# A hybrid decoder trunk on one core: the layer loop written out, and the expert-pass loops of TensorE and VectorE entered for one pass and ended by a count read inside the body

**Profile.** One profiled execution on the slowest core, in us unless ns is written; L12 is line 12 of the kernel. 1 busy time (PEld: TensorE's weight loads), 2 busy tenths in 40 slices (PEclk: granted clock), 3 DMA queues, 4 the chain that ended last, 5 costly groups with the idle time before them and its releaser, 6 DMA issues.

```text
span 1474.5 us, 18333 instructions
## 1 busy us (share of the span) xinstructions
PE 1372.8 (93%) x6608; PEld 793.0 (54%) x6608; DVE 430.0 (29%) x1090; ACT 412.4 (28%) x672; POOL 337.3 (23%) x152
## 2 busy tenths in 40 slices
PE   6999999899999999999978988998999999999997
PEld 5777777644444444433466876885444444444433
DVE  4455343421211211211155544344121121121111
ACT  3545464411111111111154555542111111111111
POOL 3675558300000000000046654781000000000000
PEclk9898999999999999999979999999999999999999
DMA  5435338879999999999933443496999999999995
GB/s 188 168 132 211 115 115 318 366 304 426 427 428 427 427 429 427 427 428 428 394 127 118 169 172 114 177 376 246 422 427 427 429 428 426 427 427 428 427 429 233
DMA packets 73358, 479.75 MB, mean 325 GB/s; under 512 B 11952, under 2 KB 17072, under 8 KB 48432
## 3 DMA queue, kind: packets, MB, share of 16 engines
q1 hardware_dynamic: 72544, 477.86, 79.0%
q10 hardware_dynamic: 720, 0.63, 0.2%
HBM read 477.42 MB, written 1.05 MB: 325 GB/s over the span
## 4 chain that ended last, share of the span: by engine, by line
PE 68%; DMA 17%; DVE 6%; ACT 4%; issue 3%; DVEq 2%; SPq 0%; ACTq 0%
PE bank L959 22%; DMA ring<-w_e_up 16%; PE bank L1000 13%; PE bank L708 7%; PE bank L710 7%; PE bank L709 7%; PE bank L1014 4%; PE bank L927 2%; PE bank L812 1%; ACT qkv L1173 1%; DVE y_lo L1686 1%; PE bank L980 1%; DMA ring<-w_in 1%; PE bank L781 1%; ACT y_hi L1246 1%
## 5 line engine op out<-in xcount | busy, mean ns | idle before, releaser
L1261 POOL TENSOR_TENSOR w_lo<-ring,w_hi 128x1024 fp32r<-128x1024 f32 (+1 forms) x144 | 327.7, 2298 | 653.8 <-ACT w_hi L1078 653.4
L959 PE MATMUL bank<-ring,units 128*64 128x512 f32 x2048 | 458.4, 600 | 19.3 <-DMA ring<-w_e_up 16.0
L959 PEld LDWEIGHTS bank<-ring,units 128*64 128x64 f32 x2048 | 146.5, 138 | 282.0 <-issue 270.6
L1000 PE MATMUL bank<-ring,qkv 128*64 128x512 f32 x1024 | 226.8, 594 | 4.1
L708 PE MATMUL bank<-w_hi,h_hi 128*128 128x512 f32 (+1 forms) x448 | 184.2, 411 | 1.9 <-ACT gates L1134 1.9
L709 PE MATMUL bank<-w_lo,h_hi 128*128 128x512 f32 (+1 forms) x448 | 178.8, 399 | 0.0
L710 PE MATMUL bank<-w_hi,h_lo 128*128 128x512 f32 (+1 forms) x448 | 178.5, 399 | 0.0
L1078 ACT ACTIVATE w_hi<-ring 128x1024 fp32r<-128x1024 f32 (+1 forms) x144 | 143.6, 1013 | 77.6 <-PE bank L710 65.6
L1000 PEld LDWEIGHTS bank<-ring,qkv 128*64 128x64 f32 x1024 | 84.7, 137 | 125.6 <-issue 124.9
L1238 ACT ACT_TABLE_LOAD x32 | 41.1, 1283 | 305.7 <-PE bank L959 305.7
L1686 DVE TENSOR_TENSOR y_lo<-bank,y_hi 128x512 fp32r<-128x512 f32 x64 | 44.3, 692 | 212.6 <-ACT y_hi L1244 179.6
(11 more groups left out here) (196 smaller groups left out, 1229.5 us busy)
## 6 DMA issues: line engine op xcount, KB each, us to landing
ring<-w_e_up SPq DMA_DIRECT2D x64, 2048.0 KB, 26.1
ring<-w_e_gate SPq DMA_DIRECT2D x64, 2048.0 KB, 25.9
ring<-w_e_down SPq DMA_DIRECT2D x62, 2048.0 KB, 25.2
ring<-w_in SPq DMA_DIRECT2D x24, 2048.0 KB, 7.8
ring<-w_out SPq DMA_DIRECT2D x4, 2048.0 KB, 9.0
ring<-w_in SPq DMA_DIRECT2D x4, 1024.0 KB, 6.5
ring<-w_proj_c SPq DMA_DIRECT2D x4, 1024.0 KB, 7.3
ring<-w_e_down SPq DMA_DIRECT2D x4, 1024.0 KB, 39.0
```

What stands on the lines that cost most here:

```text
L959: mm = nc.tensor.matmul(bank[4 + m][SLOTS * e:SLOTS * e + SLOTS, :], units[:, unit(q, u, c), SLOTS * e:SLOTS * e + SLOTS], slab(j, 2 * m + ...
L1000: mm = nc.tensor.matmul(bank[7 - h][SLOTS * e:SLOTS * e + SLOTS, :], hidT[:, c, SLOTS * e:SLOTS * e + SLOTS], slab(j, 4 + e)[:, D * c + W ...
L1261: nc.gpsimd.tensor_tensor(w_lo[:, n % QBUFS, 0:w], ring[slot_of(n // 4)][:, w * (n % 4):w * (n % 4) + w], w_hi[:, n % QBUFS, 0:w].bitcast( ...
```

**Timings so far.**

| | before |
|---|---|
| time, median of 3 (lowest to highest) | 1477.34 us (1473.49 to 1478.3) |
| the profiled execution: its own time, span | 1476.32 us, 1474.5 us |
| TensorE busy, weight loads busy | 1372.8 us (93%), 793.0 us (54%) |
| VectorE, ScalarE, GpSimd busy | 430.0, 412.4, 337.3 us |
| moved by DMA | 479.75 MB, mean 325 GB/s |
| first matmul of the expert passes (L927) | 291.70 and 1018.65 us |
| 400 to 700 us | DMA at 427 GB/s, TensorE busy 289.76 us |
| 740 to 750 us | TensorE busy 0.84 us |

**Task.**

```python
D_MODEL, SEQ, DEPTH = 1024, 256, 2
N_GROUPS, EXPERTS_PER_GROUP, EXPERT_TOPK, D_EXPERT = 4, 8, 2, 512

for l in range(DEPTH):
    # one projection to 6728 columns, MoBA + indexer-selected + differential attention,
    # three gated branches, w_out
    x = mixer_sublayer(x, cos, sin, l, ...)
    hn = rms_norm(x, norm_ffn[l]).reshape(b * s, d)
    x = x + hier_moe(hn, ...).reshape(b, s, d)

def hier_moe(xn, w_group, b_group, w_router, b_router, w_e_gate, w_e_up, w_e_down):
    g_logits = xf @ w_group + b_group
    g_prob = softmax(g_logits);  _, g_idx = top_k(g_logits, 1)
    e_logits = (xf @ w_router + b_router).reshape(n, N_GROUPS, EXPERTS_PER_GROUP)
    e_top, e_idx = top_k(e_logits of the group, EXPERT_TOPK)
    weights = g_w[:, None] * softmax(e_top)
    # for each token and each of its 2 experts e:
    hid = silu(xi @ w_e_gate[e]) * (xi @ w_e_up[e])
    out[token] += weight * (hid @ w_e_down[e])
```

**Change tried.** The layer loop is a Python loop, so that each layer's instructions are written out, and the layer is a constant. TensorE and VectorE enter the pass loop with a register that holds 1; `npass` is loaded into it inside the body: on TensorE behind the down products of pair 14 of 16, on VectorE after the first four gathers have been taken out. VectorE computes `npass` there too (`passes_needed`), in every pass, and signals `routed` once a pass; the other engines say when they have read it (`npass_read`, `npass_read_pe`). What was at the end of VectorE's pass (ranks less 64, picks of quads 0 and 1, weights of pair 0) stands at its top, with the experts' weights (`expert_weights`), and the first pass goes through it as well. The rank is made in one step, `(rank + 65) * chosen`, from which the top of the pass subtracts 64, and is compared with 1 to 64. Constants in `row` are moved for this.

```diff
@@ -285,7 +285,7 @@
         row = sb("row", [P, 72])
-        iota64, limits = row[:, 0:64], row[:, 64:67]
+        iota64, iota_one, limits = row[:, 0:64], row[:, 1:65], row[:, 65:68]
         lamc = sb("lamc", [P, DEPTH, 2])
@@ -552,7 +554,7 @@
-            with sp.Fori(0, DEPTH) as L:
+            for L in range(DEPTH):
                 p0 = count_of(sp, passes)
@@ -656,8 +658,9 @@
                 load_pass(p0)
-                wait_apart(sp, routed, L + 1)
+                wait_apart(sp, routed, p0 + 1)
                 n = sp.value_load(npass[0:1, 0:1], min_val=1, max_val=4)
+                sp.sem_inc(npass_read, 1)
                 with sp.If(n > 1):
@@ -930,7 +933,7 @@
-                    pe.wait_ge(pick_ready, 2 * L + PICKS * now + 1)
+                    pe.wait_ge(pick_ready, PICKS * now + 1)
                     gather(0, 7, 0)
@@ -967,7 +970,7 @@
                                 pe.wait_ge(xgT_ready, GATHERS * now + 2 * j + 4)
-                            pe.wait_ge(pair_w_ready, L + PAIRS * now + j + 1)
+                            pe.wait_ge(pair_w_ready, PAIRS * now + j + 1)
                             for t in range(NT):
@@ -1024,17 +1027,20 @@
                             next_quad(now, j)
+                        if j == PAIRS - 2:
+
+                            wait_apart(pe, routed, now + 1)
+                            pe.reg_mov(n_pass, pe.value_load(npass[0:1, 0:1], min_val=1, max_val=4))
+                            pe.sem_inc(npass_read_pe, 1)
                         if j + 1 < PAIRS:
                             gate_and_up(now, j + 1)
                         scatter(now, j)
-                one_pass(0)
-                wait_apart(pe, routed, L + 1)
-                n_pass = pe.value_load(npass[0:1, 0:1], min_val=1, max_val=4)
-                with pe.If(n_pass > 1):
-                    with pe.Fori(1, n_pass) as ps:
-                        one_pass(ps)
+                n_pass = pe.alloc_register(f"n_pass_pe{L}")
+                pe.reg_mov(n_pass, 1)
+                with pe.Fori(0, n_pass) as ps:
+                    one_pass(ps)
                 pe.reg_add(passes, passes, n_pass)
@@ -1227,8 +1233,9 @@
-                wait_apart(act, routed, L + 1)
+                wait_apart(act, routed, p0 + 1)
                 n_pass = act.value_load(npass[0:1, 0:1], min_val=1, max_val=4)
+                act.sem_inc(npass_read, 1)
                 with act.Fori(0, n_pass) as ps:
@@ -1508,8 +1515,8 @@
                             dve.drain()
-                            v.tensor_tensor(nlam[:, :], nlam[:, :], lamc[:, bass.ds(L, 1), 0:1].rearrange("q a b -> q (a b)"), ALU.subtract)
-                            v.tensor_tensor(subln[:, :], subln[:, :], lamc[:, bass.ds(L, 1), 1:2].rearrange("q a b -> q (a b)").broadcast_to([P, CV]), ALU.mult)
+                            v.tensor_tensor(nlam[:, :], nlam[:, :], lamc[:, L, 0:1], ALU.subtract)
+                            v.tensor_tensor(subln[:, :], subln[:, :], lamc[:, L, 1:2].broadcast_to([P, CV]), ALU.mult)
                             dve.drain()
@@ -1599,23 +1606,15 @@
                 dve.wait_ge(rank_mm, L + 1)
-                v.tensor_scalar(rank[:, :, 0:NE], bank[5][:, 0:NT * NE].rearrange("q (t e) -> q t e", t=NT), 1.0, None, ALU.add)
+
+                v.scalar_tensor_tensor(out=rank[:, :, 0:NE], in0=bank[5][:, 0:NT * NE].rearrange("q (t e) -> q t e", t=NT), scalar=float(SLOTS + 1),
+                                       in1=chosen[:, :, :], op0=ALU.add, op1=ALU.mult)
                 v.tensor_reduce(count[:, :], bank[5][:, 2 * NE:4 * NE].rearrange("q (t e) -> q e t", t=NT), AX.X, ALU.add)
                 dve.drain()
-                v.tensor_reduce(cmax[:, :], count[:, :], AX.X, ALU.max)
-                v.tensor_tensor(rank[:, :, 0:NE], rank[:, :, 0:NE], chosen[:, :, :], ALU.mult)
-                dve.drain()
-
-                v.tensor_tensor(over[:, :], limits, cmax[:, 0:1].broadcast_to([P, 3]), ALU.is_lt)
-                v.tensor_scalar(rank[:, :, 0:NE], rank[:, :, 0:NE], 1.0, None, ALU.subtract)
-                dve.drain()
-                v.tensor_reduce(npf[:, :], over[:, :], AX.X, ALU.add)
-                dve.drain()
-                v.tensor_scalar(npass[:, :], npf[:, :], 1.0, None, ALU.add).then_inc(routed, 1)
                 def slots_of(q, i):
                     shape = [P, NT, 4, SLOTS]
-                    v.tensor_tensor(pick_of[i][:, :, :, :].rearrange("q t u (e s) -> q t (u e) s", e=2), iota64.unsqueeze(1).unsqueeze(1).broadcast_to(shape),
+                    v.tensor_tensor(pick_of[i][:, :, :, :].rearrange("q t u (e s) -> q t (u e) s", e=2), iota_one.unsqueeze(1).unsqueeze(1).broadcast_to(shape),
                                     rank[:, :, bass.ds(4 * q, 4)].unsqueeze(3).broadcast_to(shape), ALU.is_equal).then_inc(pick_ready, 1)
@@ -1623,31 +1622,35 @@
-                slots_of(0, 0)
-
-                dve.wait_ge(gexp_ready, L + 1)
-                v.tensor_reduce(gsum[:, :], gexp[:, :, :], AX.X, ALU.add)
-                dve.wait_ge(eexp_ready, L + 1)
-                v.tensor_scalar(edif[:, :], eexp[:, :], 1.0, None, ALU.add)
-                dve.drain()
-                v.tensor_tensor(gsum[:, :], gsum[:, :], edif[:, :], ALU.mult)
-                dve.drain()
-                v.reciprocal(ew[:, :, 0], gsum[:, :])
-                dve.drain()
-                v.tensor_tensor(ew[:, :, 1], ew[:, :, 0], eexp[:, :], ALU.mult)
-                dve.drain()
-                for oh, k in ((oh1, 0), (oh2, 1)):
-                    v.tensor_tensor(oh[:, :, :], oh[:, :, :], ew[:, :, k:k + 1].broadcast_to([P, NT, NE]), ALU.mult)
-                dve.drain()
-                v.tensor_tensor(wt[:, :, 0:NE], oh1[:, :, :], oh2[:, :, :], ALU.add)
-                v.tensor_copy(pair_w[:, :, 2:3], rstd[:, :].unsqueeze(2))
-                dve.drain()
-                weights_of(0)
-                slots_of(1, 1)
-                wait_apart(dve, routed, L + 1)
-
-                dve.sem_inc(smalls_free, 1)
-                n_pass = dve.value_load(npass[0:1, 0:1], min_val=1, max_val=4)
+                def passes_needed():
+
+                    v.tensor_reduce(cmax[:, :], count[:, :], AX.X, ALU.max)
+                    dve.drain()
+                    v.tensor_tensor(over[:, :], limits, cmax[:, 0:1].broadcast_to([P, 3]), ALU.is_lt)
+                    dve.drain()
+                    v.tensor_reduce(npf[:, :], over[:, :], AX.X, ALU.add)
+                    dve.drain()
+                    v.tensor_scalar(npass[:, :], npf[:, :], 1.0, None, ALU.add).then_inc(routed, 1)
+
+                def expert_weights():
+
+                    dve.wait_ge(gexp_ready, L + 1)
+                    v.tensor_reduce(gsum[:, :], gexp[:, :, :], AX.X, ALU.add)
+                    dve.wait_ge(eexp_ready, L + 1)
+                    v.tensor_scalar(edif[:, :], eexp[:, :], 1.0, None, ALU.add)
+                    dve.drain()
+                    v.tensor_tensor(gsum[:, :], gsum[:, :], edif[:, :], ALU.mult)
+                    dve.drain()
+                    v.reciprocal(ew[:, :, 0], gsum[:, :])
+                    dve.drain()
+                    v.tensor_tensor(ew[:, :, 1], ew[:, :, 0], eexp[:, :], ALU.mult)
+                    dve.drain()
+                    v.tensor_tensor(elm[:, :, :], oh1[:, :, :], ew[:, :, 0:1].broadcast_to([P, NT, NE]), ALU.mult)
+                    v.tensor_tensor(wt[:, :, 0:NE], oh2[:, :, :], ew[:, :, 1:2].broadcast_to([P, NT, NE]), ALU.mult)
+                    dve.drain()
+                    v.tensor_tensor(wt[:, :, 0:NE], wt[:, :, 0:NE], elm[:, :, :], ALU.add)
+                    v.tensor_copy(pair_w[:, :, 2:3], rstd[:, :].unsqueeze(2))
+                    dve.drain()
@@ -1694,20 +1697,28 @@
+                dve.sem_inc(smalls_free, 1)
+                n_pass = dve.alloc_register(f"n_pass_dve{L}")
+                dve.reg_mov(n_pass, 1)
                 with dve.Fori(0, n_pass) as ps:
                     now = dve.snap(p0 + ps)
+                    v.tensor_scalar(rank[:, :, 0:NE], rank[:, :, 0:NE], float(SLOTS), None, ALU.subtract)
+                    dve.drain()
+                    slots_of(0, 0)
+                    expert_weights()
+                    weights_of(0)
+                    slots_of(1, 1)
                     for n, (b, c) in enumerate(((7, 0), (6, 2), (5, 4), (7, 6))):
                         units_out(now, 0, b, c, n)
+                    passes_needed()
+                    wait_apart(dve, routed, p0 + ps + 1)
+                    dve.reg_mov(n_pass, dve.value_load(npass[0:1, 0:1], min_val=1, max_val=4))
                     with dve.Fori(0, QUADS // 2 - 1) as i:
                         two_quads(now, i)
                     two_quads(now, QUADS // 2 - 1, last=True)
-                    dve.drain()
-                    v.tensor_scalar(rank[:, :, 0:NE], rank[:, :, 0:NE], float(SLOTS), None, ALU.subtract)
-                    dve.drain()
-                    slots_of(0, 0)
```

(20 more changed lines are left out.)

**After the run.** The kernel now needs 0.63% less time.

The kernel after took 1466.96 us (median of 4, 1464.92 to 1469.55), before 1476.64 us: a ratio of 0.9937, 95% interval 0.9915 to 0.9959. Measured once more, after took 1468.78 us (4 runs) against 1476.02 us, ratio 0.995 (0.993 to 0.9969). The forecast was 1472.8 us with a range down to 1467.5.

A forecast was written before the change was run, and what follows sets the result against it. It took the weight stream (427 GB/s), the routing before its first slabs are used and TensorE's 9.2 us layer-step rest as limits; 1.0 us routing plus 3.5 us step gave 4.5 us, so 1472.8 us, range 1467.5 to 1477.5.

The forecast's parts named there:

- the step between the layers: From layer 0 to layer 1, where TensorE does nothing for 9.2 us: 3.5 us were expected to be saved.
- the routing: VectorE's chain before the first slabs are used: 0.5 us saved a layer, 1.0 us in all.
- ScalarE's term: At the layer step, ScalarE's jump back to the layer's top goes: 2.0 us of its 3.59 us without issue.
- TensorE's term: At the layer step, count load, jump over second pass body and jump back go or come earlier: 0.7 us of 1.02.
- a price of 0 for the work that VectorE loses at the pass's end: In the expert pairs, TensorE did not wait for this VectorE work, so removing it was priced at 0.
- the 0.25 charged: In the routing on VectorE, the cost put on entering the pass loop: 0.25 us.
- the load of the count and the old loop entry: In the routing of before, both were said to hide in a VectorE wait of 0.62 us.
- The clock's term of 0.8 us: In the 5 us after the layer step, TensorE's clock is 0.61; a shorter rest may give 0.8 us.
- the waits without a layer register: In the mixers, waits that no longer use a layer register were expected to gain 0.

**Why the prediction was wrong.**

The prediction named the right two places and put 3.5 us on the step between the layers and 1.0 us on the routing, 4.5 us in all. Measured were 9.7 us in the first comparison and 7.2 in a second; at equal clock 7.6 us (1475.8 less 1468.2). "At equal clock" here and below is an estimate from the 45 runs of before, whose time falls by 0.92 us for each 0.001 of mean granted TensorE clock.

**Main cause: the step between the layers got 5.8 us shorter.** From the last scatter of layer 0 to the first projection product of layer 1 it was 12.48 and 12.23 us in two traces of before, and 6.52 and 6.58 us in two of after. It took two parts of the change together. The layer loop written out shortened it to 9.6 us only, and the new passes and routing under the old layer loop to 11.6 us. With the layer loop and TensorE's new pass it was 11.8 us; when VectorE's preparation of a next pass was left out of that kernel as well, it fell to 6.0 us, and the time to 1470.0 us from 1476.0.

**The step that failed first: the size of ScalarE's term, 2.0 us where 4.9 went.** The prediction read that ScalarE issues nothing for 3.59 us before its table load, and gave the jump back to the layer's top 2.0 us, since leaving the two inner loops would stay, and it left the table load in place. In after nothing is left between ScalarE's last `y_hi` and its first `w_hi` (end 734.21, start 734.16): leaving the inner loops costs nothing that the trace shows, and the 1.28 us of the table load went too. Together 4.9 us instead of 2.0. With the loop put back on ScalarE alone, 2.72 us of issue and the table load of 1.28 us were there again, and TensorE rested 7.32 us instead of 3.26. At the top of a loop ScalarE may come from two places with different tables; that this is why the load stood there is argued and not shown. The Trainium skill, in "ScalarE activation tables: per-element evaluation and per-set limits", section "Table sets in the compiler and the runtime", says that the back end places table loads per block; the trace agrees, as the load at the loop's top vanishes once there is no loop. "ScalarE: Activation LUTs" in the Trainium skill, section "What ACT_TABLE_LOAD costs", has 1283 ns for one, and the rows here show 1.28 us.

**TensorE's term was about right.** Expected were 0.7 us of the 1.02 by which it was late after ScalarE's copies (0.89 in a second trace). It is 0.05 us late once the count is loaded at pair 14 and no second body is jumped over. With the layer loop put back on TensorE alone it still rested 3.26 us: the jump back hides. So the decision behind the last pair was the 1 us, and not the jump.

**The step that failed second: a price of 0 for the work that VectorE loses at the pass's end, as TensorE did not wait for it.** That was true of before, where ScalarE and TensorE were late anyway. A wait that is hidden behind another one has no price until the other is gone. With ScalarE 5 us sooner, GpSimd also began 5 us sooner, and VectorE's two picks for a pass that never comes ran beside it: 3.45 us with only the layer loop written out and 5.67 us with TensorE's new pass besides, instead of 1.29, and a copy of 128x4 elements took 2.3 us instead of 0.17. TensorE then waited 2.0 and 5.4 us for VectorE between its transposes. The Trainium skill, in "SBUF — State Buffer", section "SBUF: two separate sides", says that VectorE with two SBUF inputs and a GpSimd instruction that reads SBUF take a shared port pair as an exclusive lock for a whole instruction, and that the one that starts second waits. The picks have two SBUF inputs and the traces agree with that rule. A pick that is held up is lengthened by up to 2.2 us (2.90 instead of 0.69), about one GpSimd instruction of 2.3 us; where the first pick was not held up (0.69 us), GpSimd's first subtraction took 2.91 us instead of 2.36. By moving the picks to the pass's top the change kept them away from GpSimd. This is also why its parts are worth less alone: at equal clock 3.5 us for the layer loop and 2.0 for the passes, but 7.6 together.

**Routing: the part up to the first gather was forecast well, what hung on it was not.** Rank to first gather went from 2.20 to 1.64 us, 0.56 a layer, where 0.5 was forecast, with 0.27 us for the loop's entry against the 0.25 charged. But the prediction also said that the load of the count and the old loop entry hid in VectorE's 0.62 us of idle time before its first eviction. They didn't. The row names TensorE as releaser, but in the kernel with only the layer loop written out the gather's matmuls had gone on while VectorE stood idle 0.60 us, and TensorE then waited 0.79 us for that eviction before it could gather the last quarter (in before TensorE gathers at half clock there, and no such wait shows):

```profile
289.60 2.67 DVE L1656 TENSOR_TENSOR units<-bank,g_ffn 128x512 f32<-128x512 f32 x4 [0.60 <-PE bank L927]
290.34 0.39 PE L927 MATMUL bank<-pick,x_hi 128*128 128x256 f32 x1 [0.79 <-DVE units L1656]
```

In after VectorE goes straight on from the second pick to the eviction. From the rank to the first credit for the weight stream it is 14.8 us in both layers of both traces of before; in after 13.0 us in layer 0 and 14.2 in layer 1. That is 1.8 and 0.6 us. A stretch of half clock lies on the gathers in all four chains of before (granted clock 0.66 from 292 to 297 us) and in layer 1 of after, but not in layer 0 of after. The kernel with only the layer loop written out has the old routing and full clock there, and its chains took 14.2 and 14.0 us. So at full clock the new routing gave 1.1 to 1.3 us a layer, where 0.5 was forecast, and about 0.5 of the 1.8 us is the clock's.

**0.8 us that nobody forecast came at the very end.** The last store took 4.8 us from issue to landing in both traces of before and 4.0 us in both of after; it took 4.0 with the passes and the routing alone and 4.7 with the layer loop alone. What shortens it was not settled.

**The clock's term of 0.8 us did not show as a gain.** Right behind the step, low clock cost 5.1 us in both traces of before (743 to 754 and 738 to 749 us) and 1.7 us in both of after. But after had low stretches at other places of the same mixer, and the mean clock over all runs is the same, 0.9706 and 0.9708. Mixers lasted 254.1 to 261.1 us over all traces, and 240.7 to 244.1 us when each microsecond is counted only by its share of full clock: writing out the layer, and so the waits without a layer register, did nothing for them, as forecast.

**Something was given back.** From the first weight load after the stream's stop to the last scatter it was 435.9 to 436.0 us in all four passes of before, and 438.3 and 436.7 us in after. In after TensorE ran at half clock from 715 to 719 us, 17 us ahead of the last scatter, where little is left to hide it:

```profile
715.00:719.00 4.00, 4.00 (x12) 1.41 (x12) 0.00 (x0) 0.00 (x0) 0.00 (x0) 0.57 0.98 412
```

The passes with a low stretch in their last 30 us took 436.0 to 439.5 us over this part, those without 435.8 to 436.8. What sets the places of the low stretches was not settled.

**The sum.** Taking the mean of two traces each: 5.8 us from the step, 2.4 from the two chains and 0.8 from the last store, less 3.2 given back, is 5.8 us; the rest of the program was 1.0 us longer: 1.8 us more ahead of the rank of layer 1, where TensorE ran at half clock from 1002 to 1009 us in after, less what the mixers and the start were shorter. That is the 4.8 us between the spans (1473.9 and 1469.1). The traced executions of after were the slowest of their four runs each, at a clock of 0.968 and 0.967 against 0.970 and 0.971; at equal clock the 4.8 us become 7.5 (estimate), as in the runs.

The range's lower end, 1467.5 us, was 0.5 us above the first median of after and 1.3 us below the second: a set of four runs can fall on either side of it, but the forecast of 4.5 us was too small in both.

**What to carry to other kernels.**

Before an issue gap and a table load at a loop's top are priced, ask which part stays if the loop goes: here nothing stayed, 4.9 us a turn. When a wait is removed, look at what the engines behind it do in that time, and what starts earlier: a price of 0 for hidden work holds only while the thing that hides it is there. Preparing the next iteration at its own top rather than at the end of the last one spares the last turn the work, and keeps it away from what the other engines start there.

**What was not expected of the hardware.**

- ScalarE's jump from the end of a layer's body to its top shows as 2.7 to 3.7 us of issue in three kernels (2.72, 3.59 and 3.67), and leaving two inner loops as none. Whether the time is the fetch of instructions was not measured.
- A pick of 128x512 on VectorE took 0.69 us alone and up to 2.90 us beside GpSimd's subtraction, and a copy of 128x4 elements 2.3 us instead of 0.17. With both starting within 0.01 us, once the pick and once the subtraction was held up.
- TensorE's clock was at half rate (1.2 of 2.4 GHz) in 14 to 21 stretches of some microseconds in every traced execution. Between runs of one kernel their places moved, and with them the time by 0.92 us for each 0.001 of mean clock.
